# Down matrices of experts 3 to 31 loaded from ScalarE's DMA queue instead of SyncE's

## The chip, the cores and the metric

The kernel runs on one core of a Trainium2 chip. The metric is the device time of one execution in microseconds (us). Engines are named as the profile names them: PE is TensorE, DVE is VectorE, ACT is ScalarE, POOL is GpSimd and SP is SyncE. A "q" behind a name (SPq, ACTq, POOLq) is the part of the engine that issues instructions and DMAs. The core's DMA traffic is carried by 16 DMA engines.

## The reference: one layer with a mixture of experts

The layer takes 512 prompt frames with 16 meta tokens ahead of them, and 64 sample frames. It computes an input projection, two mixing branches (a pooling branch and a stick-breaking attention), an output projection, and then a mixture of experts. All weights and activations are 32-bit floats. Only the last part matters here:

```python
def expert_block(args):
    xb, e = args
    gate = xb @ w_gate[e]          # (1024 x 512)
    up = xb @ w_up[e]              # (1024 x 512)
    return (jax.nn.silu(gate) * up) @ w_down[e]    # (512 x 1024)
```

There are 32 experts. Each of the 576 tokens goes to the best two experts of its best group, and the two results are added with their weights. Each expert has three matrices of 2 MB, so the 32 experts read 201 MB of weights.

## The kernel before

The first 430 us or so of the program compute the mixers and the router. After that a table says which tokens go to which expert, and a loop over the 32 experts (e = 0 to 31) does the rest. The change touches this loop alone.

**Thirds and the ring.** An expert's weights are cut into three "thirds" of 2 MB. Third 3e holds the first half of the rows of gate and up, third 3e+1 the second half, and third 3e+2 the down matrix. There are 96 thirds. Each is loaded by two DMAs of 1 MB (`load_third`, whose `dma_start` is line 509). They go into a ring of 11 places in SBUF (`RING` is 11), so third i lies in place i mod 11 and can be loaded only once third i-11 has been used. Thirds 0 to 10 are loaded ahead of the loop, at fixed points of the program (lines 517 to 540).

**Who orders the loads.** SyncE issues all of them, in the order of their numbers. From third 11 on it first waits for the semaphore `thirds_done`, which PE raises by one when it has used a third:

```python
            for i in range(RING, THIRDS):
                sp.wait_ge(thirds_done, i - RING + 1)
                ring_third(i)
```

**One expert on the engines.** PE waits for third 3e (`third_in`), multiplies it (`wide_half`, line 1416), does the same with third 3e+1, transposes the gathered tokens of expert e+1 (`turn_x`, line 1406), transposes the hidden values (`turn_hidden`, line 1424) and multiplies the down matrix (`down`, line 1434). ACT does three things for each expert: `take_gate` (line 1016, silu, after `thirds_done` has reached 3e+2), `take_x` (line 1010, it copies the transposed tokens of expert e+1, without which PE can't begin expert e+1) and `take_down` (line 1022, it scales the output). DVE multiplies silu and up (line 1909) and copies the transposed hidden values (line 1913). POOL gathers the token rows two experts ahead (line 697) and adds the results to the output with an indirect DMA (line 710); both use POOL's own DMA queue.

ACT issues no DMA in this loop. Its part is a hardware loop over pairs of experts, with the last two experts written out.

Of the kernel before, what the change touches and what calls it, by code (L numbers as in the profile page):

```python
# [14 lines left out]
P = 128  # L15
# [17 lines left out]
GROUPS, PER_GROUP, EXPERTS = 4, 8, 32  # L33
# [23 lines left out]
RING = len(THIRD_AT)  # L57
# [33 lines left out]
def build(nc, x_prompt, x_sample, cache_k, cache_v, state_pool, meta, norm_mix, w_in, q_norm, k_norm, pool_mix,  # L91
          pool_scale, w_pool_out, w_sb_out, w_o, norm_ffn, w_rg, b_rg, w_re, b_re, w_gate, w_up, w_down,
          y_out, nk_prompt, nv_prompt, np_prompt, nk_sample, nv_sample, np_sample, hn_dram):
    with ExitStack() as ctx:
        def sem(name):
            return ctx.enter_context(nc.semaphore(name))
# [6 lines left out]
        def at(name, offset, shape, dt=F32):  # L103
            return nc.alloc_sbuf_tensor_at(name, shape, dt, offset=BASE + offset)
# [21 lines left out]
        h = at("h", out_off[0], [P, TILES, D])  # L126
# [117 lines left out]
        third = [at(f"third{i}", off, [P, SLOT]) for i, off in enumerate(THIRD_AT)]  # L244
# [32 lines left out]
        third_loaded = [sem(f"third_loaded{i}") for i in range(RING)]  # L277
# [101 lines left out]
        thirds_done = sem("expert_thirds_done")  # L379
# [66 lines left out]
        def _(sp):  # L446
# [53 lines left out]
            def load_third(i, e, place, done):  # L500

                kind = i % 3
                halves = third[place][:, :].rearrange("p (m n) -> p m n", m=2)
                for m in range(2):
                    if kind < 2:
                        source = long_runs((w_gate, w_up)[m][0, e])[:, kind, :]
                    else:
                        source = long_runs(w_down[0, e])[:, m, :]
                    sp.dma_start(halves[:, m, :], source).then_inc(done, 16)  # L509

            def ring_third(i):

                load_third(i, i // 3, i % RING, third_loaded[i % RING])
# [25 lines left out]
            sp.wait_ge(table_out, 1)  # L539
            ring_third(10)  # L540
            for i in range(RING, THIRDS):
                sp.wait_ge(thirds_done, i - RING + 1)
                ring_third(i)


            n_extra = sp.value_load(ctl[0:1, 0:1], min_val=0, max_val=EXTRA)
            with sp.If(n_extra > 0):
                with sp.Fori(0, EXTRA) as i:
                    with sp.If(i < n_extra):
                        e = sp.value_load(ctl[0:1, bass.ds(i + 1, 1)], min_val=0, max_val=EXPERTS - 1)  # L550
# [202 lines left out]
        def _(act):  # L753
# [23 lines left out]
            def high_part(name, i):  # L777

                if name == "k":
                    act.wait_ge(k_loaded[i], 16)  # L780
                else:
                    act.wait_ge(loaded[name], 16)
                part, _, high = row_parts(name, i)
                act.activation(high, part, ACT.Copy).then_inc(row_high, 1)
# [19 lines left out]
            for n in range(2 * TILES):  # L804
# [10 lines left out]
                if n % TILES == TILES - 1:  # L815
                    i = n // TILES
# [7 lines left out]
            for t in range(TILES):  # L824
                n = TILE_ROWS[t]
# [4 lines left out]
            for t in range(TILES):  # L830
                n, c = TILE_ROWS[t], P * t
# [5 lines left out]
            def high_gate(m):  # L837

                act.wait_ge(gate_loaded[m // 4], 16)
                if 2 <= m < 10:  # L840
                    act.wait_ge(g_made, m - 1)
                if m >= 10:
                    act.wait_ge(half_made, 2 * (m - 9))
                part, _, high = gate_piece(m)
                act.activation(high, part, ACT.Copy).then_inc(gate_split, 1)  # L845

            def high_out(br, m):

                act.wait_ge(out_loaded[2 * br + m // 4], 16)
                if m >= 2:  # L850
                    act.wait_ge(p_made, br * KD + m - 1)
                elif br == 1:
                    act.wait_ge(state_stored, 32)
                    act.wait_ge(mix_made, KW)
                part, _, high = out_piece(br, m)
                act.activation(high, part, ACT.Copy).then_inc(out_split, 1)
# [129 lines left out]
            for j in range(2):  # L986
                for t in range(TILES):
                    n = TOK_ROWS[t]
# [18 lines left out]
            def take_x(e, odd):  # L1007

                act.wait_ge(eT_made, e + 1)
                act.activation(xT[:, odd, :, :, :], ps[:, odd, :].rearrange("p (c h n) -> p c h n", c=KD // 2, h=2),  # L1010
                               ACT.Copy).then_inc(eT_out, 1)

            def take_gate(e, odd):

                act.wait_ge(thirds_done, e * 3 + 2)
                act.activation(silu[:, :], ps[:, 2 + odd, 0:F // 2], ACT.Silu).then_inc(silu_done, 1)  # L1016

            def take_down(e, odd):

                act.wait_ge(thirds_done, e * 3 + 3)  # L1020
                act.wait_ge(outs_ready, e + 1)
                act.activation(yb[:, odd, :], ps[:, 6 + odd, :], ACT.Copy, scale=out_wgt[:, odd, :]).then_inc(y_ready, 1)  # L1022

            take_x(0, 0)
            with act.Fori(0, EXPERTS // 2 - 1) as it:
                for odd in range(2):
                    take_gate(it * 2 + odd, odd)
                    take_x(it * 2 + (1 + odd), 1 - odd)
                    take_down(it * 2 + odd, odd)
            take_gate(EXPERTS - 2, 0)  # L1030
            take_x(EXPERTS - 1, 1)
            take_down(EXPERTS - 2, 0)
            take_gate(EXPERTS - 1, 1)
            take_down(EXPERTS - 1, 1)

            act.wait_ge(table_out, 1)
            n_extra = act.value_load(ctl[0:1, 0:1], min_val=0, max_val=EXTRA)
# [9 lines left out]
        def _(pe):  # L1047
# [108 lines left out]
            def pool_gate(m):  # L1156

                if m < 4:
                    pe.wait_ge(u_out, 3 * (m + 1))
                elif m < 6:  # L1160
                    pe.wait_ge(g_out, m - 3)
                else:
                    pe.wait_ge(mix_out, m - 5)
                pe.wait_ge(gate_rest, m + 1)
                _, low, high = gate_piece(m)
                columns(KD, high, low, hn_hi, hn_lo, both_halves(GATE_TURN[m], TOK)).then_inc(g_made, 1)
# [23 lines left out]
            for m in range(KD):  # L1190
                if m < 2:
                    pe.wait_ge(mix_out, m + 3)
                elif m < 4:
                    pe.wait_ge(g_out, m + 5)
                else:
                    pe.wait_ge(pool_merged, m - 3)
                pe.wait_ge(out_rest, m + 1)
                _, low, high = out_piece(0, m)
                columns(KW, high, low, mixed_hi, mixed_lo, both_halves(OUT_TURN + m, TOK)).then_inc(p_made, 1)


            def gate_half(i):

                m, j = KD + i // 2, i % 2
                b = 0 if i == GATE_HALVES - 1 else 7
                if i == 0:
                    pe.wait_ge(pool_merged, 5)
                elif b == 7:
                    pe.wait_ge(half_out, i)
                else:  # L1210
                    pe.wait_ge(beta_done, len(UNIT))
                pe.wait_ge(gate_rest, m + 1)
                _, low, high = gate_piece(m)
                target = (banks(b, 0, TOK // 2), slice(j * TOK // 2, (j + 1) * TOK // 2))
                columns(KD, high, low, hn_hi, hn_lo, (target,)).then_inc(half_made, 1)
# [750 lines left out]
```

## Time and profile before

| | us |
|---|---|
| median of 3 runs | 962.52 |
| lowest and highest of them | 960.91, 963.97 |
| the profiled execution, its own time | 960.8 |
| its span in the profile | 958.6 |
| PE busy | 803.2 |
| DVE, ACT and POOL busy | 249.6, 217.5, 154.4 |
| moved by DMA | 251.79 MB |
| of these on SyncE's queue | 230.24 MB |

The span is what the profile shows of the execution. The 2.2 us between span and own time lie around it. A profile of one execution gives durations; the median of the runs gives the time. Share of busy time is an average over a program whose first part is bound by other things than its last, so the rows further down are read by stretch of time.

### The profile page before, as it was taken

Reading aid. Unit: us, or ns where it says so; the run is one execution under the profiler, and the core shown is the slowest. Engines: PE = TensorE matmul, PEld = TensorE weight load, DVE = VectorE, ACT = ScalarE, POOL = GpSimd, SP = SyncE. Lnnn points to the kernel's source line nnn. Section 1 sums busy time; section 2 is a strip of 40 time slices with the busy share of each in tenths; the row PEclk is TensorE's granted clock in tenths of the full one; section 3 lists DMA queues with packets and bytes.
Section 4 is the critical chain, followed back from the end, with each engine's and each line's share of the span. In section 5 each row is a group of like instructions: output and inputs, shape, how many; then the busy total and the mean of one; then the engine's idle time right before and its main releaser. Section 6 shows DMA issues by size and latency. Waiting matters only on the chain.

```text
span 958.6 us, 11370 instructions
## 1 busy us (share of the span) xinstructions
PE 803.2 (84%) x4540; PEld 505.7 (53%) x4540; DVE 249.6 (26%) x465; ACT 217.5 (23%) x419; POOL 154.4 (16%) x241
## 2 busy tenths in 40 slices
PE   4999999999999998992599999977777777777774
PEld 3777899999777997772233433322222222222221
DVE  4665112334776255448000000000000000000000
ACT  4412322422666343211011111101010101010110
POOL 4010113000000041010122222211111111112110
PEclk9999999999999999995699999999999999999998
DMA  9232233220020075549799999999999999999971
GB/s 311 75 139 89 62 128 127 91 88 1 1 88 2 5 282 187 219 154 414 289 409 415 412 410 411 408 407 417 408 418 410 418 412 415 414 408 413 406 312 32
DMA packets 53023, 251.79 MB, mean 263 GB/s; under 512 B 8867, under 2 KB 8899, under 8 KB 28400
## 3 DMA queue, kind: packets, MB, share of 16 engines
q1 hardware_dynamic: 41264, 230.24, 59.0%
q0 software_dynamic: 10384, 19.82, 7.3%
q10 hardware_dynamic: 1328, 1.05, 0.4%
q8 instruction: 36, 0.59, 0.3%
q14 instruction: 11, 0.09, 0.0%
HBM read 242.82 MB, written 15.59 MB: 270 GB/s over the span
## 4 chain that ended last, share of the span: by engine, by line
PE 56%; DMA 29%; DVE 6%; SPq 5%; ACT 1%; issue 1%; POOLq 0%; ACTq 0%; POOL 0%; DVEq 0%
DMA third<-in_w_up_dram 21%; PE ps L1082 18%; PE ps L1416 10%; DMA third<-in_w_down_dram 6%; SPq L509 5%; PE ps L1434 5%; PE ps L1063 5%; PE ps L1065 5%; PE ps L1064 5%; PE ps L1236 1%; PE ps L1293 1%; DMA xr<-in_x_prompt_dram 1%; PE ps L1270 1%; DMA xg<-hn_dram,in_rows 1%; PE ps L1353 1%
## 5 line engine op out<-in xcount | busy, mean ns | idle before, releaser
L1416 PE MATMUL ps<-third,xT 128*64 128x512 f32 x1024 | 232.8, 600 | 61.2 <-DMA third<-in_w_up_dram 60.5
L1416 PEld LDWEIGHTS ps<-third,xT 128*64 128x64 f32 x1024 | 79.5, 138 | 211.9 <-issue 164.6
L1434 PE MATMUL ps<-third,hidT 128*64 128x512 f32 x512 | 116.9, 597 | 25.3 <-DMA third<-in_w_down_dram 14.3
L1909 DVE TENSOR_TENSOR hid<-silu,ps 128x256 f32<-128x256 f32 x32 | 13.5, 421 | 438.9 <-ACT silu L1016 438.9
L1082 PE MATMUL ps<-hn_hi,raw_matrices_r 128*128 128x288 f32 (+1 forms) x384 | 87.8, 296 | 0.0
L1434 PEld LDWEIGHTS ps<-third,hidT 128*64 128x64 f32 x512 | 37.6, 136 | 82.5 <-issue 60.9
L710 POOL DMA_INDIRECT out_y_dram<-yb,out_rows x32 | 51.5, 1609 | 140.4 <-ACT yb L1022 140.4
L1016 ACT ACTIVATE silu<-ps 128x256 f32<-128x256 f32 x32 | 12.3, 384 | 268.8 <-PE ps L1416 268.8
L1082 PE MATMUL ps<-hn_hi,gate_high_piece 128*128 128x288 f32 x256 | 66.6, 301 | 0.0
L1082 PE MATMUL ps<-hn_lo,gate_high_piece 128*128 128x288 f32 x256 | 65.3, 296 | 0.0
L1082 PEld LDWEIGHTS ps<-hn_hi,raw_matrices_r 128*128 128x128 f32 x384 | 63.7, 188 | 0.0
L1022 ACT ACTIVATE yb<-ps,out_wgt 128x512 f32<-128x512 f32 x32 | 22.0, 687 | 149.8 <-PE ps L1434 149.8
L1063 PE MATMUL ps<-raw_matrices_r,hn_hi 128*128 128x512 f32 (+1 forms) x120 | 48.6, 405 | 3.4 <-DVE raw_matrices_r L1523 1.9
L1064 PE MATMUL ps<-raw_matrices_r,hn_hi 128*128 128x512 f32 (+1 forms) x120 | 48.0, 400 | 0.0
L1065 PE MATMUL ps<-raw_matrices_r,hn_lo 128*128 128x512 f32 (+1 forms) x120 | 47.8, 398 | 0.0
L1082 PEld LDWEIGHTS ps<-hn_hi,gate_high_piece 128*128 128x128 f32 x256 | 44.6, 188 | 0.4 <-issue 0.2
L1082 PEld LDWEIGHTS ps<-hn_lo,gate_high_piece 128*128 128x128 f32 x256 | 44.6, 188 | 0.0
L695 POOL COPY in_rows<-idx 128x1 int32 (+1 forms) x32 | 5.9, 183 | 224.7 <-PE ps L1406 200.7
L1619 DVE TENSOR_TENSOR raw_matrices_r<-raw_matrices,gate_high_piece 128x1024 fp32r<-128x1024 f32 x16 | 20.5, 1279 | 80.0 <-ACT gate_high_piece L845 80.0
L697 POOL DMA_INDIRECT xg<-hn_dram,in_rows x32 | 34.1, 1066 | 25.5 <-POOL in_rows L695 24.7
L1668 DVE TENSOR_TENSOR_SCAN keep<-keep,zero 128x144 f32<-128x144 f32 (+4 forms) x36 | 32.7, 909 | 17.0 <-ACT keep L910 17.0
L1406 PEld LDWEIGHTS ps<-ident,xg 128*128 128x128 f32 x128 | 18.0, 209 | 34.7 <-issue 34.7
(280 smaller groups left out, 1072.9 us busy)
## 6 DMA issues: line engine op xcount, KB each, us to landing
third<-in_w_gate_dram SPq DMA_DIRECT2D x64, 1024.0 KB, 20.5
third<-in_w_up_dram SPq DMA_DIRECT2D x64, 1024.0 KB, 28.8
third<-in_w_down_dram SPq DMA_DIRECT2D x64, 1024.0 KB, 23.5
raw_matrices<-in_w_in_dram SPq DMA_DIRECT2D x7, 2048.0 KB, 8.7
raw_matrices<-in_w_in_dram SPq DMA_DIRECT2D x4, 512.0 KB, 11.6
out_raw<-in_w_pool_out_dram SPq DMA_DIRECT2D x2, 1024.0 KB, 12.7
out_raw<-in_w_sb_out_dram SPq DMA_DIRECT2D x2, 1024.0 KB, 6.3
raw_matrices<-in_w_o_dram SPq DMA_DIRECT2D x1, 2048.0 KB, 9.7
```

The source lines that it names most:

```text
L509: sp.dma_start(halves[:, m, :], source).then_inc(done, 16)
L697: pool.indirect_dma_start(out=xg[:, odd, :], out_offset=None, in_=hn_dram, in_offset=bass.IndirectOffsetOnAxis(ap=in_rows[:, odd, :].bitca ...
L710: pool.indirect_dma_start(out=y_out, in_=yb[:, odd, :], in_offset=None, out_offset=bass.IndirectOffsetOnAxis(ap=out_rows[:, odd, :].bitcas ...
L1022: act.activation(yb[:, odd, :], ps[:, 6 + odd, :], ACT.Copy, scale=out_wgt[:, odd, :]).then_inc(y_ready, 1)
L1063: pe.matmul(out, x_high, high[:, k, :], start=(k == 0), stop=False)
L1064: pe.matmul(out, x_high, low[:, k, :], start=False, stop=False)
L1065: return pe.matmul(out, x_low, high[:, k, :], start=False, stop=(k == KD - 1))
L1082: ins = pe.matmul(out, m[:, k, :], x[:, k, cols], start=(k + part == 0), stop=(k == chunks - 1 and part == 2))
L1416: ins = pe.matmul(out, xT[:, odd, c, hf, :], mats[:, c, :, s * F // 2:(s + 1) * F // 2], start=(hf + c == 0), stop=(hf == 1 and c == KD // ...
L1434: ins = pe.matmul(banks(6 + odd, 0, BANK, SLOTS, s * SLOTS), hidT[:, k % (KF // 2), k // (KF // 2), :], mat[:, k, s * HALF_D:(s + 1) * HAL ...
L1619: dve.tensor_tensor(part_r, part, high.bitcast(F32), ALU.subtract).then_inc(gate_rest, 1)
L1668: dve.tensor_tensor_scan(kp[:, CW - keys:CW][:, ::-1], kp[:, CW - keys:CW][:, ::-1], zero[:, :].to_broadcast([P, keys]), 1.0, ALU.mult, AL ...
```

## The change

SyncE's loop skips every third whose number leaves 2 when divided by 3, which are the down matrices of experts 3 to 31 (29 of them, 58 DMAs). The down matrices of experts 0 to 2 are thirds 2, 5 and 8 and are still issued by SyncE ahead of the loop. ACT issues the down matrix of expert e+3 right after `take_gate(e)` and ahead of `take_x(e+1)`, into the same place of the ring, with the same two DMAs, and raises the same semaphore. ACT's loop is written out in full instead of being a hardware loop.

```diff
@@ SyncE
             for i in range(RING, THIRDS):
-                sp.wait_ge(thirds_done, i - RING + 1)
-                ring_third(i)
+                if i % 3 < 2:
+                    sp.wait_ge(thirds_done, i - RING + 1)
+                    ring_third(i)
@@ ScalarE
+            def load_down(e):
+
+                i = 3 * e + 2
+                halves = third[i % RING][:, :].rearrange("p (m n) -> p m n", m=2)
+                rows = w_down[0, e].rearrange("(h p c) n -> p h (c n)", h=2, p=P)
+                act.wait_ge(thirds_done, i - RING + 1)
+                for m in range(2):
+                    act.dma_start(halves[:, m, :], rows[:, m, :]).then_inc(third_loaded[i % RING], 16)
+
             take_x(0, 0)
-            with act.Fori(0, EXPERTS // 2 - 1) as it:
-                for odd in range(2):
-                    take_gate(it * 2 + odd, odd)
-                    take_x(it * 2 + (1 + odd), 1 - odd)
-                    take_down(it * 2 + odd, odd)
-            take_gate(EXPERTS - 2, 0)
-            take_x(EXPERTS - 1, 1)
-            take_down(EXPERTS - 2, 0)
-            take_gate(EXPERTS - 1, 1)
-            take_down(EXPERTS - 1, 1)
+            for e in range(EXPERTS):
+                take_gate(e, e % 2)
+                if 3 <= e + 3 < EXPERTS:
+                    load_down(e + 3)
+                if e + 1 < EXPERTS:
+                    take_x(e + 1, 1 - e % 2)
+                take_down(e, e % 2)
```

## Rows read from the trace of the kernel before

**Rows 1.** The page: PE's busy time, then DMA in 40 slices.

```profile
PE 803.2 (84%) x4540; PEld 505.7 (53%) x4540; DVE 249.6 (26%) x465; ACT 217.5 (23%) x419; POOL 154.4 (16%) x241
...
DMA  9232233220020075549799999999999999999971
GB/s 311 75 139 89 62 128 127 91 88 1 1 88 2 5 282 187 219 154 414 289 409 415 412 410 411 408 407 417 408 418 410 418 412 415 414 408 413 406 312 32
```

**Rows 2.** The chain that ended last, by engine.

```profile
PE 56%; DMA 29%; DVE 6%; SPq 5%; ACT 1%; issue 1%; POOLq 0%; ACTq 0%; POOL 0%; DVEq 0%
```

**Rows 3.** Timeline of PE (start us, us, line), experts 9, 10, 13, 31.

```profile
583.06 7.07 PE L1416 MATMUL ps<-third,xT 128*64 128x512 f32 x32
...
592.17 3.65 PE L1434 MATMUL ps<-third,hidT 128*64 128x512 f32 x16 [0.61 <-DVE hidT L1913]
595.62 7.07 PE L1416 MATMUL ps<-third,xT 128*64 128x512 f32 x32
...
638.84 3.65 PE L1416 MATMUL ps<-third,xT 128*64 128x512 f32 x16 [1.90 <-DMA third<-in_w_up_dram]
...
932.90 3.65 PE L1416 MATMUL ps<-third,xT 128*64 128x512 f32 x16 [1.38 <-DMA third<-in_w_up_dram]
937.72 3.65 PE L1416 MATMUL ps<-third,xT 128*64 128x512 f32 x16 [1.16 <-DMA third<-in_w_up_dram]
942.31 0.51 PE L1424 MATMUL ps<-ident,hid 128*128 128x128 f32 x2 [0.94 <-DVE hid L1909]
943.93 3.65 PE L1434 MATMUL ps<-third,hidT 128*64 128x512 f32 x16 [1.11 <-DMA third<-in_w_down_dram]
```

**Rows 4.** Stretches: engines' busy time, then granted clock, DMA share, GB/s.

```profile
450.00:455.00 5.00, 3.41 (x14) 3.05 (x14) 4.24 (x25) 0.00 (x0) 0.00 (x0) 0.50 1.01 426
...
472.00:473.00 1.00, 1.00 (x8) 0.29 (x6) 0.00 (x0) 0.00 (x0) 0.00 (x0) 1.00 0.00 0
...
850.00:900.00 50.00, 36.44 (x162) 12.97 (x162) 2.54 (x6) 5.04 (x10) 9.51 (x15) 1.00 1.02 410
...
920.00:930.00 10.00, 7.50 (x36) 2.71 (x34) 0.84 (x2) 0.98 (x2) 0.30 (x2) 1.00 0.77 299
...
942.00:944.00 2.00, 0.58 (x4) 0.39 (x6) 0.68 (x2) 0.00 (x0) 0.00 (x0) 1.00 0.09 37
```

**Rows 5.** Timeline of SyncE's queue: each row one issue or two (x2).

```profile
458.58 0.43 SPq L509 DMA_DIRECT2D third<-in_w_up_dram  x1
473.63 0.80 SPq L509 DMA_DIRECT2D third<-in_w_down_dram  x2
477.06 0.33 SPq L509 DMA_DIRECT2D third<-in_w_gate_dram  x1
...
578.63 9.35 SPq L509 DMA_DIRECT2D third<-in_w_down_dram  x2
...
909.34 8.39 SPq L509 DMA_DIRECT2D third<-in_w_down_dram  x2
```

**Rows 6.** Timeline of all engines around ACT's work for the first expert.

```profile
477.07 0.38 ACT L1016 ACTIVATE silu<-ps 128x256 f32<-128x256 f32 x1 [9.05 <-PE ps L1416]
...
477.74 0.60 ACT L1010 ACTIVATE xT<-ps 128x512 f32<-128x512 f32 x1 [0.28 <-PE ps L1406]
...
482.53 2.77 PE L1416 MATMUL ps<-third,xT 128*64 128x512 f32 x12
```

**Rows 7.** Timeline of ACT: its only DMA issues of 512 KB.

```profile
1.31 1.08 ACTq L758 DMA_DIRECT2D xr<-in_x_prompt_dram  x2
```

**Rows 8.** Tile third, SyncE's issues from 600 to 920 us.

```profile
DMA to landing us min/median/max: 14.6/27.4/32.1
```

**Rows 9.** Tile xg, POOL's gathers from 600 to 960 us.

```profile
DMA to landing us min/median/max: 6.5/6.6/7.1
```

**Rows 10.** Tile out_y_dram, POOL's scatters from 600 to 960 us.

```profile
DMA to landing us min/median/max: 3.7/8.9/9.7
```

## Prediction

> **What bounds the kernel now.** I read the page first. PE is busy 84% of the span, which looks like the bound. But the DMA slices stand at 9 and near 410 GB/s from the 21st slice on, about 480 us, almost to the end [rows 1]. The chain that ended last is 29% DMA and 5% SyncE's queue, and both lie in the experts' loop [rows 2]. So I went on by stretch.
>
> PE's timeline has two parts. Up to about expert 11 nothing waits for weights: from the gate work of expert 9 to that of expert 10 is 595.62 - 583.06 = 12.56 us. From about 620 us on each step waits for a third's DMA. The 18 periods from expert 13 (638.84) to expert 31 (932.90) average 16.34 us [rows 3]. From then on the loop is bound by DMA, and PE has some 4 us of slack in each expert.
>
> How fast can the DMA go? SyncE issues third 11 at 473.63, and PE begins to use third 95 at 943.93, right as it lands [rows 3, 5]. That is 470.3 us for 85 thirds, or 5.53 us a third, POOL's traffic in between included. The DMA share is full throughout (1.02 at 850 to 900 us). Then it falls to 0.77, and to 0.09 at 942 to 944 us, while PE still waits for third 95 [rows 4]. So the 16 DMA engines don't end together. The last one to finish sets every landing, and it is never idle between 473.63 and 943.9. A third ends when this engine has done its share, and I take 5.53 us as its price for one third.
>
> SyncE's issues are slow in this stage (9.35 us for a pair at 578.63, against 0.80 us at 473.63) [rows 5], but this is back-pressure. Data land 27.4 us after issue [rows 8], about five thirds are under way, and the engines have no gap. Making SyncE's queue shorter buys nothing by itself.
>
> **The start.** Third 10 was issued at 458.58, and the DMA share is 0.00 at 472 to 473 us: all 16 engines are out of work until PE has used third 0 and SyncE issues third 11 at 473.63 [rows 4, 5]. Third 11 is a down matrix. After the change ACT issues it behind `take_gate(0)`, whose silu starts at 477.07 [rows 6], and SyncE's first issue is third 12, which goes out at 477.06. Nothing is loaded in between: the engines start 477.06 - 473.63 = 3.43 us later. After this they don't run dry. Two thirds are there at 477, which is 11 us of work, and the next comes at about 483. This delay is carried to the end, because from there on the slowest DMA engine has work all the time.
>
> **The order of landing.** The bytes are the same, but their order isn't. A down matrix no longer stands behind the gate and up thirds issued before it. What does a transfer on another queue do beside SyncE's backlog? POOL's gathers land in 6.6 us, SyncE's thirds in 27.4 [rows 8, 9], so another queue goes past the backlog. With equal turns a down matrix gets half of each DMA engine and lands 2 x 5.53 = 11 us after its issue. It is used three experts later, so it is far too early. The Trainium skill (DMA: Bandwidth & Descriptors, "Queues, rings and completion order") says that each DMA engine takes turns between the queues that have work, packet by packet; by it the tail below costs 12.1 us in all, by first come, first served only the 3.4 us of the start. The gathers in this trace go with the former.
>
> In the steady state this is harmless: when PE waits for gate and up of expert e, three down matrices lie landed, eight thirds of gate and up are outstanding, and the DMA stays full. The bill comes at the end. All work of the slowest DMA engine is done at 943.93 + 3.43 = 947.36. The last third to land is now 94 and not 95: ACT issues third 95 after `take_gate(28)`. At that moment six thirds of gate and up are left (87, 88, 90, 91, 93, 94), of which 3.65 us of 87 are moved, and 95. That is 7 x 5.53 - 3.65 = 35 us of work, so it is at about 912, and 95 lands at about 923. Third 88 then lands at 947.36 - 4 x 5.53 = 925.2. From there only gate and up come, two in 11.1 us, and PE, which needs 12.56 us for an expert, becomes the bound:
>
> The gate work on third 88 starts at 925.2. The down work of expert 29 starts 5.7 us later (592.17 less 586.48, where the second half of the 7.07 us at 583.06 starts). The gate work of expert 30 follows 3.45 us after it (595.62 - 592.17), that of expert 31 another 12.56 us on, and its down work 9.11 us on (592.17 - 583.06) [rows 3]. The sum is 925.2 + 5.7 + 3.45 + 12.56 + 9.11 = 956.0. Before it is 943.93. So the last down work starts 12.1 us later: 3.4 from the start, 8.7 from the order. Behind it all stays as it is.
>
> If third 95 lands later, but before 94, DMA sets the end: 947.36 + 5.7 = 953.1, or 9.1 us more. If it lands last, as now, only the 3.4 us stay.
>
> **What the change adds on ACT.** Two issues for each of 29 experts. A free issue costs 0.33 to 0.54 us [rows 5, 7], so a pair takes about 0.8 to 1.1 us ahead of `take_x`. The wait in `load_down` is for 3e+1, and `take_gate` has already waited for 3e+2, so it holds nothing. Behind it are queued `take_x(e+1)` and `take_down(e)`, and PE waits for the first: xT is ready at 478.34, and PE needs it at 482.53 [rows 6]. The 4.2 us of slack hide the pair. If ACT is held as SyncE is (9.35 us for a pair), PE starts some experts 5 us late. DMA's backlog absorbs this, as no transfer waits for it. What stays is the last pair, behind `take_gate(28)`: PE would start third 88 at about 926.2 instead of 925.2, so 1 us at most. I take 0. Writing out the loop removes a few branches on an engine that idles, 0.
>
> **POOL's queue.** A gather or scatter beside two busy queues takes longer, at most twice its time if all of it is waiting. Gathers, 6.6 to 13 us, are issued behind one expert's `turn_x` and needed at the next one's, a period of 16.3 us later. Scatters, 8.9 to 18 us, have the same period, and the output that a late one holds back isn't waited for by PE before the next expert's down work [rows 3, 9, 10]. I take 0.
>
> **A second hardware queue's effect on the rate** is not in the trace. The nearest rows: SyncE's weights alone move at 426 GB/s, and with POOL's short rows beside them at 410 [rows 4]. If turns between queues cost this 3.8%, and two hardware queues overlap 11 us of each 16.6, it is 2.5% of 440 us: 11 us more. If instead a second queue lifted 410 to 426, it would be 3.8% less, 16.5 us. I take 0, as one queue alone fills the engines.
>
> **Sum.** 960.8 + 12.1 = 972.9 us against the profiled execution's own time (its span of 958.6 and 2.2 around it). The median of the runs is 1.7 us above that execution, so I expect 974.6 us.
>
> **Rivals.**
> First come, first served: ACT's transfers line up behind all that SyncE has issued. For it speaks only that ACT's and SyncE's are both hardware queues, while the gathers are not. Then the start's 3.4 us are all: 966, within a hair of what can be told from no change. Chance 0.12.
> The second queue fills bubbles: the rate goes to 426 GB/s. This is the case of the other side. It would give -16.5 + 12.1 = -4.4 us, 958, and it decides from a gain of 2.7% in rate on. Against it, the DMA share is already 1.02 with one queue [rows 4]. Chance 0.06. The Trainium skill (same page, "Issuing engines are not separate DMA queues") says that a second issuing engine saves only the time to initiate the DMA. By that rule this change has nothing to gain, since SyncE's time isn't on the path.
> Turns between queues cost rate: up to 11 us more, 985. For it, the 410 against 426; against it, short rows explain these. Chance 0.10.
> Part of the gain and part of the cost meet within 0.3%: 0.06.
> My forecast, 9 to 14 us more (971.5 to 976.5): 0.66.
>
> **The numbers.** A difference of 0.3%, 2.9 us, is about what a measurement of this kernel can tell. The first-come case lies just past it, so I count a third of it as no change. Slower 0.84, same 0.10, faster 0.06. The range from 965.5 to 982 takes in most of the first-come case and half of the turn cost.
>
> **What the profile after should show.** No DMA between about 470 and 477 us. Down matrices landing in about 11 us on ACTq, gate and up in 30 to 40 on SPq. PE waiting for third<-in_w_up, hardly ever for third<-in_w_down, with periods still near 16.6 us until the last two, which shrink to 12.6. The last down work released by DVE hidT, not by a DMA, at about 956. If down matrices land in 25 us or more on ACTq, the order step is wrong. If the mean GB/s from 500 to 900 us isn't 405 to 417, the rate step is. If PE waits for ACT xT, ACT's issues weren't hidden.

## The result and the profile after

The changed kernel takes 973.64 us in the median of 4 runs (971.97 to 975.89), the kernel before 961.71 us beside it (4 runs, 960.24 to 963.97). The ratio is 1.0121, with a 95% interval from 1.0104 to 1.0137, so the change costs 11.9 us (10.0 to 13.2). It was forecast at 974.6 us. The profiled execution took 971.97 us, 11.2 more than that of before.

The page of the changed kernel, with the same lines as [rows 1] and the DMA queues (q1 is SyncE's, q10 ACT's, q0 POOL's):

```profile
PE 820.0 (85%) x4540; PEld 519.2 (54%) x4540; DVE 249.7 (26%) x465; ACT 217.6 (22%) x419; POOL 154.7 (16%) x241
...
DMA  9232233220020155649599999999999999999951
GB/s 312 70 138 88 80 130 113 78 87 1 2 87 2 67 217 185 260 183 422 211 411 410 412 410 417 414 408 415 409 417 411 417 413 416 407 415 406 418 212 15
...
q1 hardware_dynamic: 32912, 169.42, 43.3%
q10 hardware_dynamic: 9680, 61.87, 15.4%
q0 software_dynamic: 10384, 19.82, 7.2%
```

The change did what it says: 61 MB moved over to ACT's queue. The rate in the loop is still 406 to 418 GB/s. Two slices of the loop stand out. The 20th, where the loop starts, fell from 289 to 211 GB/s, and the 39th, where the loads run out, from 312 to 212. A slice is a fortieth of the span, so the slices of the two kernels don't cover quite the same stretches; the timelines tell more.

The start first, in the timelines of SyncE and ACT. Beside them [rows 5] has an issue at 473.63 that has no counterpart here:

```profile
459.89 0.43 SPq L509 DMA_DIRECT2D third<-in_w_up_dram  x1
478.36 0.33 SPq L509 DMA_DIRECT2D third<-in_w_gate_dram  x1
```

```profile
478.36 0.39 ACT L1017 ACTIVATE silu<-ps 128x256 f32<-128x256 f32 x1 [8.81 <-PE ps L1423]
478.37 0.84 ACTq L1032 DMA_DIRECT2D third<-in_w_down_dram  x2
479.25 0.60 ACT L1011 ACTIVATE xT<-ps 128x512 f32<-128x512 f32 x1 [0.51 <-PE ps L1413]
```

Third 10 is issued 1.31 us later than before in this execution (459.89 against 458.58), for reasons that lie ahead of the loop. The first issue of the loop comes 4.73 us later (478.36 against 473.63). The difference, 3.42 us, is the change's. ACT's pair of issues takes 0.84 us, and xT is ready at 479.85, four microseconds before it is needed.

The end, in PE's timeline (answers to [rows 3]; line 1423 is the gate and up work, line 1441 the down work):

```profile
900.38 3.65 PE L1423 MATMUL ps<-third,xT 128*64 128x512 f32 x16 [0.59 <-DMA third<-in_w_up_dram]
910.22 5.13 PE L1423 MATMUL ps<-third,xT 128*64 128x512 f32 x16 [6.18 <-DMA third<-in_w_up_dram]
...
917.41 3.65 PE L1441 MATMUL ps<-third,hidT 128*64 128x512 f32 x16 [0.61 <-DVE hidT L1920]
920.86 7.07 PE L1423 MATMUL ps<-third,xT 128*64 128x512 f32 x32
...
946.00 7.07 PE L1423 MATMUL ps<-third,xT 128*64 128x512 f32 x32
953.99 0.51 PE L1431 MATMUL ps<-ident,hid 128*128 128x128 f32 x2 [0.93 <-DVE hid L1916]
955.11 3.65 PE L1441 MATMUL ps<-third,hidT 128*64 128x512 f32 x16 [0.61 <-DVE hidT L1920]
```

The last wait for a DMA is the one for third 85 (expert 28) at 910.22. Three experts and a half follow at PE's own pace, with no DMA behind any "<-". Before, PE waited for DMA up to the last down matrix. When did the loads end? SyncE's last issue and its landing:

```profile
L509 SPq DMA_DIRECT2D third<-in_w_up_dram x1: 442/442/442, 912.2 to 912.2; - x1
...
DMA to landing us min/median/max: 20.9/28.2/35.5
```

912.2 + 35.5 = 947.7 us. So all weights are in 3.8 us later than before (943.9), and PE starts its last down work 7.4 us after that, where before it started at once. 3.8 + 7.4 = 11.2 us is the whole difference of the two profiled executions.

The same 11.2 us can be split at the first issue of the loop. It comes 4.7 us later, of which 1.3 us lie ahead of the loop and 3.4 are the start. From it to the start of the last down work 470.30 us pass before (473.63 to 943.93) and 476.75 here (478.36 to 955.11), which is 6.5 us more. The 1.3 us can't be put down to the change: in b1, b2 and c1 below, whose code is that of the kernel before up to there, third 10 is issued 0.9 to 1.8 us later too.

Landing times in the tile view of third, for ACT's issues from 500 to 930 us, and then for SyncE's from 600 to 930 us (27.4 in [rows 8]):

```profile
L1032 ACTq DMA_DIRECT2D third<-in_w_down_dram x54: 334/405/463, 503.5 to 915.8; - x54
...
DMA to landing us min/median/max: 9.3/12.5/16.2
```

```profile
DMA to landing us min/median/max: 15.6/37.2/46.9
```

Down matrices go past SyncE's backlog. POOL's gathers take 7.9 us instead of 6.6 (medians).

### The profile page after: what moved, and what is told of

It is laid out like the page before. It is cut to its first block, busy times and chain, and to the rows that moved or that the text cites. A ratio compares the mean times of both kernels' runs of the same rounds, so it can differ in the third digit from the quotient of the medians.

```text
span 969.7 us, 11249 instructions
## 1 busy us (share of the span) xinstructions
PE 820.0 (85%) x4540; PEld 519.2 (54%) x4540; DVE 249.7 (26%) x465; ACT 217.6 (22%) x419; POOL 154.7 (16%) x241
## 4 chain that ended last, share of the span: by engine, by line
PE 60%; DMA 29%; DVE 6%; ACT 2%; SPq 1%; issue 1%; POOLq 0%; POOL 0%; DVEq 0%; ACTq 0%
DMA third<-in_w_up_dram 28%; PE ps L1089 18%; PE ps L1423 13%; PE ps L1441 6%; PE ps L1070 5%; PE ps L1072 5%; PE ps L1071 5%; PE ps L1243 1%; DMA raw_matrices<-in_w_in_dram 1%; PE ps L1300 1%; SPq L509 1%; PE ps L1277 1%; PE ps L1431 1%; PE ps L1360 1%; DMA xg<-hn_dram,in_rows 1%
## 5 line engine op out<-in xcount | busy, mean ns | idle before, releaser
L1423 PE MATMUL ps<-third,xT 128*64 128x512 f32 x1024 | 251.6, 642 | 61.4 <-DMA third<-in_w_up_dram 60.8
L1423 PEld LDWEIGHTS ps<-third,xT 128*64 128x64 f32 x1024 | 88.7, 148 | 218.0 <-issue 145.3
L1441 PEld LDWEIGHTS ps<-third,hidT 128*64 128x64 f32 x512 | 40.4, 136 | 73.9 <-issue 73.9
## 6 DMA issues: line engine op xcount, KB each, us to landing
third<-in_w_down_dram ACTq DMA_DIRECT2D x58, 1024.0 KB, 12.5
third<-in_w_down_dram SPq DMA_DIRECT2D x6, 1024.0 KB, 11.5
```

Of the source, the lines that this page charges most:

```text
L1423: ins = pe.matmul(out, xT[:, odd, c, hf, :], mats[:, c, :, s * F // 2:(s + 1) * F // 2], start=(hf + c == 0), stop=(hf == 1 and c == KD // ...
L1441: ins = pe.matmul(banks(6 + odd, 0, BANK, SLOTS, s * SLOTS), hidT[:, k % (KF // 2), k // (KF // 2), :], mat[:, k, s * HALF_D:(s + 1) * HAL ...
```

## The experiments

Every kernel was timed in turns with the kernel before on the same chip. Differences are the ratio's excess times the median of before (963.1 us, in the last run 963.0).

| kernel | us, median | ratio (95%) | difference, us |
|---|---|---|---|
| a1_first_down_on_sync | 969.63 | 1.0071 (1.0054 to 1.0088) | +6.8 (5.2 to 8.5) |
| a2_last_down_on_sync | 973.11 | 1.0097 (1.0075 to 1.0119) | +9.3 (7.2 to 11.5) |
| a3_last_two_downs_on_sync | 968.24 | 1.0057 (1.0037 to 1.0077) | +5.5 (3.6 to 7.4) |
| a4_first_and_last_two_on_sync | 963.06 | 1.0008 (0.9991 to 1.0025) | +0.8 (-0.9 to 2.4) |
| again (the changed kernel) | 972.57 | 1.0091 (1.0074 to 1.0108) | +8.8 (7.1 to 10.4) |
| b1_start_late | 966.09 | 1.0034 (1.0021 to 1.0048) | +3.3 (2.0 to 4.6) |
| b2_one_queue_downs_early | 971.23 | 1.0086 (1.0069 to 1.0102) | +8.3 (6.6 to 9.8) |
| c1_last_thirds_in_pieces | 960.56 | 0.9970 (0.9955 to 0.9986) | -2.9 (-4.3 to -1.3) |
| c2_start_and_end_in_pieces | 960.49 | 0.9977 (0.9968 to 0.9986) | -2.2 (-3.1 to -1.3) |

One profiled execution of each gives the start and the end apart. The first column is the time from the last issue for third 10 to the first issue of the loop, the second the time from there to the start of PE's last down work:

| kernel | start, us | behind it, us |
|---|---|---|
| before | 15.05 | 470.30 |
| the changed kernel | 18.47 | 476.75 |
| a1 | 14.68 | 476.55 |
| a2 | 18.28 | 476.58 |
| a3 | 18.61 | 472.76 |
| a4 | 15.46 | 472.96 |
| again | 18.21 | 480.50 |
| b1 | 18.52 | 470.34 |
| b2 | 15.47 | 478.45 |
| c1 | 15.65 | 468.67 |
| c2 | 13.21 | 470.56 |

**Undoing parts of the change.** Four kernels leave most down matrices on ACT and give some back to SyncE.

The first down matrix only:

```diff
-                if i % 3 < 2:
+                if i % 3 < 2 or i == 11:
...
-                if 3 <= e + 3 < EXPERTS:
+                if 4 <= e + 3 < EXPERTS:
```

> The changed kernel, but SyncE issues the down matrix of expert 3 (third 11) as before; ACT issues those of experts 4 to 31. Order theory (3.4 us because nothing is loaded until PE has used a second third, the rest because down matrices land too early and leave PE only gate and up work at the end): the start's share comes back, so 8.5 us slower than before instead of 11.9. Rival (a second hardware queue costs something on every transfer that moves to it: rate, ACT's time, PE's clock): 28 of 29 transfers remain, so 11.5 us slower.

Measured +6.8 us. 28 of the 29 transfers are still on ACT, and the cost falls from 11.9 us. A cost for each transfer would leave 11.5, which lies outside the interval. The changed kernel measured a second time, below, gives 8.8 us, with an interval that overlaps this one; the start's share rests on the trace, where the first issue comes as early as before (14.68 us), and on b1.

The last one only (`i % 3 < 2 or i == 95` on SyncE, `3 <= e + 3 < EXPERTS - 1` on ACT):

> The changed kernel, but SyncE issues the down matrix of expert 31 (third 95) last of all; ACT issues those of experts 3 to 30. Order theory: what counts is how many thirds are still to land when PE gets third 85, the last it had to wait for in the changed kernel's trace. These are 7 in both (87, 88, 90, 91, 93, 94, 95), so PE's own 3.5 experts of work behind it still set the end: 9 to 11.9 us slower than before. If only the place of the very last transfer mattered, 3.4 us slower. Rival (cost per transfer): 11.5 us.

Measured +9.3 us, so giving back the last transfer alone gains nothing that can be told. If only the place of the last down matrix counted, 3.4 us would be left, and that is excluded. Its PE timeline shows the same end as the changed kernel's, the last wait for third 85 and then 44.86 us to the last down work:

```profile
910.63 5.11 PE L1423 MATMUL ps<-third,xT 128*64 128x512 f32 x16 [6.21 <-DMA third<-in_w_up_dram]
...
955.49 3.65 PE L1441 MATMUL ps<-third,hidT 128*64 128x512 f32 x16 [0.61 <-DVE hidT L1920]
```

The last two (`i % 3 < 2 or i >= 92` on SyncE, `3 <= e + 3 < EXPERTS - 2` on ACT):

> The changed kernel, but SyncE issues the down matrices of experts 30 and 31 (thirds 92 and 95) in their old place; ACT issues those of experts 3 to 29. Order theory: when third 85 lands 8 thirds are still to come instead of 7, so it lands 5.5 us earlier, PE's work behind it ends before third 95 lands, and DMA sets the end again, as before. Only the start's 3.4 us stay: 3.4 to 5 us slower than before. Rival (cost per transfer, 27 of 29 remain): 11.1 us.

Measured +5.5 us, against 9.3 with one more transfer on ACT. The number is near what was expected, but the stated reason isn't quite what the trace shows. DMA doesn't set the end again:

```profile
893.93 5.00 PE L1423 MATMUL ps<-third,xT 128*64 128x512 f32 x16 [6.85 <-DMA third<-in_w_up_dram]
...
951.25 3.65 PE L1441 MATMUL ps<-third,hidT 128*64 128x512 f32 x16 [0.61 <-DVE hidT L1920]
```

The last wait is now for third 82 (expert 27), and 57.3 us of PE's own work follow. When third 82 lands, 10 thirds are left (84, 85, 87, 88 and 90 to 95), which at 5.53 us are 55.3 us of loading. PE's way is 2.0 us longer. The same sum for the changed kernel: 7 thirds or 38.7 us at the landing of third 85, against 44.9 us of PE's work, 6.2 us longer. So by this sum the end costs 2.0 us here and 6.2 us there, on top of the start's 3.4: 5.4 and 9.6 us. It is a rough sum, as it prices every third alike; the second table gives 2.5 and 6.5 us for the same two.

Both ends together (`i % 3 < 2 or i == 11 or i >= 92` on SyncE, `4 <= e + 3 < EXPERTS - 2` on ACT):

> The changed kernel, but SyncE issues the down matrices of experts 3, 30 and 31; ACT issues those of experts 4 to 29, 26 of them. Order theory: both parts of the cost are gone, 0 to 1 us slower than before, with the down matrices still landing early in the middle of the loop. Rival (cost per transfer, 26 of 29 remain): 10.7 us slower.

Measured +0.8 us (-0.9 to 2.4); the sum with 2.0 us for the end lies within. The 2.7 us of the second table are just above, but they come from one execution of 965.95 us, where the median is 963.06. 26 transfers, or 55 MB, on ACT's queue cost nothing that can be told. This is the run that speaks most plainly against any cost of the second queue itself, and against any gain from it.

**The changed kernel again**, since 11.9 us was more than 9.6.

> The changed kernel once more, beside the runs of this group. Order theory, as the first group left it (3.4 us from the start; at the end PE's own work behind the last third it waits for, 85, is 6.2 us longer than the landing of the 7 thirds that are left): 9.6 us slower than before. The first measurement was 11.9 us; if it repeats, about 2 us have a cause that the theory doesn't have.

Measured +8.8 us (7.1 to 10.4). The two measurements of the same kernel, 11.9 and 8.8, have intervals that overlap between 10.0 and 10.4, so the extra 2 us didn't repeat; 9.6 lies in the second interval and just below the first.

But the cost of the end isn't one number. The profiled execution of this run is its slowest, 977.02 us, and its last wait for a DMA is another one:

```profile
927.32 5.64 PE L1423 MATMUL ps<-third,xT 128*64 128x512 f32 x16 [6.16 <-DMA third<-in_w_up_dram]
...
960.15 3.65 PE L1441 MATMUL ps<-third,hidT 128*64 128x512 f32 x16 [0.61 <-DVE hidT L1920]
```

Here PE waits for third 88 (expert 29), and 32.8 us of its own work follow, with only 4 thirds or 22.1 us still to land: 10.7 us longer. The second table has 10.2 us for this end, against 6.5 in the other execution of the same program. So the end costs more or less with the place at which PE's last long wait falls. Of the four executions traced with third 92 on ACT, three (the changed kernel, a1, a2) wait last for third 85 and this one for third 88. What decides it isn't known.

**The causes put into the kernel before**, without ACT and without a second queue.

The start alone:

```diff
-                sp.wait_ge(thirds_done, i - RING + 1)
+                sp.wait_ge(thirds_done, max(i - RING + 1, 2))
```

> The kernel before, SyncE alone, with one wait changed: third 11 is issued when PE has used two thirds instead of one. Order theory: the DMA engines start 3.4 us later and nothing makes up for it, so 3.4 us slower. Rival (the ring has 11 places, so a late start is absorbed by the backlog): no change.

Measured +3.3 us. One wait, at one of 85 loads, moved by one step. In the trace the start is 3.5 us later and what follows takes as long as before (470.34 against 470.30 us). The end looks like that of before, with PE waiting for DMA up to its last down matrix:

```profile
943.00 3.65 PE L1416 MATMUL ps<-third,xT 128*64 128x512 f32 x16 [1.15 <-DMA third<-in_w_up_dram]
947.60 0.50 PE L1424 MATMUL ps<-ident,hid 128*128 128x128 f32 x2 [0.94 <-DVE hid L1909]
949.22 3.65 PE L1434 MATMUL ps<-third,hidT 128*64 128x512 f32 x16 [1.12 <-DMA third<-in_w_down_dram]
```

The order alone:

```diff
-            for i in range(RING, THIRDS):
+            for i in [*range(RING, 90), 92, 95, 90, 91, 93, 94]:
```

> The kernel before, SyncE alone, no DMA on ACT, but near the end the down matrices of experts 30 and 31 (thirds 92 and 95) are issued ahead of third 90, so that 90, 91, 93 and 94 land last. Order theory: the gate work on third 90 can't start before 927.3 on the profile's axis of before (three thirds ahead of the end of all loading at 943.9), and behind it PE has 5.5 + 5.7 + 3.45 + 9.1 us to the start of its last down work, at 951.1 or a little later where PE's clock has dropped in its long wait: 7 to 9 us slower, with one queue and nothing on ACT. Rival (cost of a second queue or of ACT's issues): no change.

Measured +8.3 us. Nothing is on ACT, the bytes are the same, and only six thirds land in another order. PE's timeline (experts 29 to 31):

```profile
913.64 3.65 PE L1434 MATMUL ps<-third,hidT 128*64 128x512 f32 x16 [1.01 <-DMA third<-in_w_down_dram]
929.75 9.46 PE L1416 MATMUL ps<-third,xT 128*64 128x512 f32 x32 [12.46 <-DMA third<-in_w_up_dram]
...
953.82 3.65 PE L1434 MATMUL ps<-third,hidT 128*64 128x512 f32 x16 [0.61 <-DVE hidT L1913]
```

PE stands idle for 12.46 us while thirds 92 and 95 land, which it can't use yet, and then has two experts' work left that it can't hurry. The loading itself isn't later: the last load is issued at 917.41 and lands 27.0 us behind, 469.0 us after the first issue of the loop, where it is 470.3 before.

**A version that beats both kernels.** If the end is the last landing plus the work that can't start before it, smaller last pieces should gain. From the kernel before, third 94 is loaded and used in two pieces and third 95 in four:

```diff
+            for c in range(2):
+                for m in range(2):
+                    at_c = slice(m * SLOT // 2 + c * D, m * SLOT // 2 + (c + 1) * D)
+                    sp.dma_start(third[(THIRDS - 2) % RING][:, at_c],
+                                 long_runs((w_gate, w_up)[m][0, EXPERTS - 1])[:, 1, c * D:(c + 1) * D]
+                                 ).then_inc(gate_piece_in[c], 16)
...
+            for k in range(KF):
+                sp.dma_start(third[(THIRDS - 1) % RING][:, k * D:(k + 1) * D],
+                             w_down[0, EXPERTS - 1].rearrange("(h p c) n -> p h c n", h=2, p=P)[:, k // 2, k % 2, :]
+                             ).then_inc(last_piece[k], 16)
```

PE waits for `gate_piece_in[c // 2]` and `last_piece[k]` inside the two matrix products.

> The kernel before, with third 94 loaded and used in two pieces and third 95 in four, each with its own semaphore, bytes and order unchanged. Order theory: the end is the last landing plus the PE work that can't start before it. That work shrinks from 3.65 us to 0.9 us, and the gate work ahead of it ends 1.8 us earlier: 2 to 2.7 us faster. Rival (the end is not tied to the last landing): no change.

Measured -2.9 us, or 0.3%. The profiled execution shows part of it:

```profile
934.67 7.09 PE L1432 MATMUL ps<-third,xT 128*64 128x512 f32 x32 [1.37 <-DMA third<-in_w_up_dram]
942.69 0.50 PE L1440 MATMUL ps<-ident,hid 128*128 128x128 f32 x2 [0.93 <-DVE hid L1929]
943.76 3.65 PE L1452 MATMUL ps<-third,hidT 128*64 128x512 f32 x16 [0.56 <-issue]
```

The gate work on third 94 runs on without a wait, and the last down work is no longer released by a DMA. PE now does all of it behind its start, so the piece of 0.9 us that was expected isn't reached; PE's own chain is the limit.

The start in pieces as well: two quarters of third 11 as soon as half of third 0 is used.

```diff
+            for c in range(2):
+                if c == 0:
+                    sp.wait_ge(half_used, 1)
+                else:
+                    sp.wait_ge(thirds_done, 1)
+                for m in range(2):
+                    sp.dma_start(third[0][:, (2 * m + c) * D:(2 * m + c + 1) * D], rows[:, m, c, :]).then_inc(
+                        third_loaded[0], 16)
```

> As the kernel with thirds 94 and 95 in pieces, and also the start: third 11 (the down matrix of expert 3) is loaded in four pieces, two of them as soon as PE has used half of third 0, the others when all of it is used. Order theory: the DMA engines get work some 3 us earlier (about 470.7 instead of 473.6 on the axis of before), and all landings move by that: 4.5 to 5.7 us faster than the kernel before. Rival (the start doesn't count): as without it, 2 to 2.7 us faster.

Measured -2.2 us (-3.1 to -1.3). This one missed: the early start added nothing that can be told. SyncE's first issue comes at 472.77, where it is 475.09 with pieces only at the end. Stretches of this kernel, and then of the one with pieces only at the end (their loops start at 469.25 and 469.17):

```profile
474.00:475.00 1.00, 1.00 (x8) 0.28 (x4) 0.00 (x0) 0.00 (x0) 0.00 (x0) 1.00 0.93 201
475.00:476.00 1.00, 1.00 (x8) 0.28 (x5) 0.00 (x0) 0.00 (x0) 0.00 (x0) 1.00 0.92 258
476.00:477.00 1.00, 1.00 (x8) 0.42 (x6) 0.00 (x0) 0.00 (x0) 0.00 (x0) 1.00 0.85 254
477.00:478.00 1.00, 1.00 (x7) 0.19 (x2) 0.00 (x0) 0.07 (x1) 0.00 (x0) 1.00 1.08 373
478.00:480.00 2.00, 1.13 (x8) 0.78 (x10) 0.84 (x2) 0.91 (x2) 0.48 (x2) 1.00 1.02 367
480.00:485.00 5.00, 5.00 (x24) 2.03 (x26) 0.00 (x0) 0.69 (x1) 1.04 (x3) 1.00 0.99 366
```

```profile
476.00:477.00 1.00, 1.00 (x6) 0.28 (x4) 0.00 (x0) 0.00 (x0) 0.00 (x0) 1.00 0.91 180
477.00:478.00 1.00, 1.00 (x8) 0.28 (x4) 0.00 (x0) 0.00 (x0) 0.00 (x0) 1.00 0.89 377
478.00:480.00 2.00, 1.66 (x10) 0.87 (x6) 0.46 (x2) 0.98 (x2) 0.18 (x1) 1.00 1.00 422
480.00:485.00 5.00, 4.47 (x22) 1.94 (x24) 0.38 (x1) 0.69 (x1) 1.33 (x3) 1.00 1.00 419
```

The engines are busy from 474 instead of 476 us, but at 201 to 373 GB/s. By 485 us the first kernel has moved 0.20 + 0.26 + 0.25 + 0.37 + 0.73 + 1.83 = 3.65 MB, the second 0.18 + 0.38 + 0.84 + 2.10 = 3.50 MB. The lead of two microseconds is down to 0.15 MB, 0.4 us, and the last down work starts 0.4 us earlier (943.33 against 943.76). Why the rate is low isn't shown. The pieces have rows of 4 KB instead of 8 KB, but those of the last thirds have them too, and this kernel moves 340 GB/s at a DMA share of 0.94 from 920 to 930 us. The rows alone don't explain the 201 to 258 GB/s of the first two stretches. So the start's price holds in one direction (b1), and whether it can be earned in the other stays open.

## Why the prediction was right

**The bound.** Right. The loop's rate is 406 to 418 GB/s with two queues as with one, and the experiment without ACT (b1) carries one late start, 3.5 us in its trace, through 85 thirds to the end. A shorter queue on SyncE bought nothing: a4 is within 0.3% of before.

**The start, 3.43 us.** Right to a tenth: 3.42 us in the trace, 3.3 us (2.0 to 4.6) when put into the kernel before by itself. Taking it out (a1) brings the first issue back and leaves 6.8 us.

**The order of landing, 8.7 us.** The mechanism is right, and b2 shows it with one queue and nothing on ACT. The size isn't one number, as the two executions of the changed kernel show: 6.5 us behind the first issue in one, 10.2 in the other. Measured where it stands alone (a1), it is 6.8 us (5.2 to 8.5), so 8.7 was too high there. The prediction took third 88 as the last one that PE waits for, landing at 925.2. The execution traced in `again` goes that way: PE starts on third 88 447.7 us after the first issue of the loop, and the prediction had 448.1. In the other one third 95 was issued at 915.4, not 912, and took 15.9 us, not 11, so it wasn't done ahead of third 88, as the prediction had it. Third 88 landed at 921.0 (879.33 and 41.7 us), before PE came to it at 924.4, and the last wait was for third 85, from which PE needs 44.9 us, against 38.7 for the loads that are left. For a third 95 that lands late, but before 94, the prediction had a case of its own, in which DMA sets the end. It didn't: third 94 landed at 947.7, and PE came to it at 949.5. A second term was left out, PE's clock in the work behind a long wait (below). It adds 1.5 us to the work on third 85 and 2.0 to that on third 88.

That the total of 12.1 lay so near the first measurement of 11.9 is partly luck. Start and end sum to 9.9 us in the first trace and to 13.4 in the second, and the second measurement is 8.8.

**Periods.** I expected steady periods of 16.6 us with the last two at 12.6. The last three are at 12.57 us, and before them the waits come in lumps: 60.8 us in 15 waits of up to 6.9 us, where before they were 60.5 us in 40 waits of up to 1.9. The likely reason is that the down matrices lie ready, so that only gate and up thirds are waited for; it wasn't tested. Why the lumps fall where they do, and so which third is the last one waited for, isn't shown either.

**ACT.** Right: a pair of issues takes 0.84 us in front of `take_x` and is hidden. It was never held as SyncE's is (0.46 us at most for one issue, while SyncE had one of 10.06 us in the same stage), so that bound is excluded.

**The rate of two hardware queues.** The two rivals, 11 us more and 16.5 us less, are both refuted by a4 and by the rate.

**First come, first served.** Refuted: 12.5 us from issue to landing on ACT's queue, 37.2 us on SyncE's. The rule of the Trainium skill (DMA: Bandwidth & Descriptors, "Queues, rings and completion order") that each DMA engine takes turns between queues goes with this in kind. As equal turns it is only near: two times 5.53 is 11 us, the trace has 9.3 to 16.2.

## What to carry to other kernels

In this loop DMA is the bound and its engines don't run dry. There a load moved to another queue changed no rate but the order of landing, and the order counted at the end. So compare, for the last third that the matrix engine waits for, the loads still to come with the work still to do. Profile such an end more than once, as the last wait can fall elsewhere in the next execution. Look at where the stream starts, too; here a first load issued one step later was paid for in full (b1). The same delay in the middle, where loads are queued, wasn't tried. Before moving issues off an engine, ask whether anything waits for its issuing: here the long issues only mirrored DMA's backlog, and 26 transfers less on that queue gained nothing (a4).

## What was new about the hardware

PE's granted clock falls in long waits. In the changed kernel it averages 0.92 from 600 to 900 us, against 1.00 before. Stretches around the wait for third 85, which ends at 910.22 (the third number from the right is the granted clock as a share of 2.4 GHz):

```profile
904.00:906.00 2.00, 0.04 (x2) 0.00 (x0) 0.00 (x0) 0.00 (x0) 0.00 (x0) 1.00 0.98 414
906.00:908.00 2.00, 0.00 (x0) 0.00 (x0) 0.00 (x0) 0.00 (x0) 0.00 (x0) 0.60 1.02 365
908.00:910.00 2.00, 0.00 (x0) 0.00 (x0) 0.00 (x0) 0.00 (x0) 0.00 (x0) 0.50 1.09 410
...
912.00:913.00 1.00, 1.00 (x6) 0.39 (x4) 0.00 (x0) 0.00 (x0) 0.00 (x0) 0.50 1.09 459
913.00:914.00 1.00, 1.00 (x8) 0.32 (x6) 0.00 (x0) 0.00 (x0) 0.00 (x0) 0.88 0.99 418
```

The work on third 85 takes 5.13 us behind a wait of 6.18 us, instead of 3.65; in b2, 9.46 us behind a wait of 12.46 us, instead of 7.07. The clock falls to its lower level of 1.2 GHz while PE stands idle, stays there for the first part of the work and then returns to 2.4 GHz. The waits of the kernel before, up to 1.9 us each, don't lower it. In the middle of the loop nothing of this is seen in the rate, 412 GB/s from 600 to 900 us with and without it; at the end it lies on the path.

ACT's issues aren't held when SyncE's are. ACT's took 0.33 to 0.46 us each throughout, in a stage in which SyncE's took 4.0 us in the median for a gate half and up to 12.5. Whether ACT's transfers hold SyncE's issues isn't told apart: before, a gate half took 2.4 us in the median.
